# A block with latent attention, short convolution and routed experts on one core: who makes the three-way split of the normalised rows

## The chip, the cores and the metric

One Trainium2 chip, one of its cores. The metric is the device time of one execution of the program in microseconds (us); a kernel is given by the median of its runs. The profile is one more execution, recorded by the hardware profiler.

## The reference

One layer over 256 latent tokens of width 2048, with 256 context tokens beside them, all in float32. Cut to what matters:

```python
h_new = h_x + ga_x * merge_head_groups(o_mla, o_conv, p)        # attention and convolution, w_out
xf = modulated_norm(h_new, ffn_norm, sf_x, scf_x)               # (256, 2048)

s = sigmoid(xf @ w_router)                                      # 32 experts in 4 groups
idx, w = route(...)                                             # best 2 groups, best 4 experts, weights x 2.5
comb = sum(one_hot(idx, 32) * w[..., None], axis=1)
a = silu(xf @ w_exp_gate[e]) * (xf @ w_exp_up[e]) * comb[:, e]  # each expert e: 2048 -> 256
routed = sum_e a[e] @ w_exp_down[e]                             # 256 -> 2048
shared = (silu(xf @ w_sh_gate) * (xf @ w_sh_up)) @ w_sh_down    # 2048 -> 512 -> 2048
out = rmsnorm(h_new + gf_x * (routed + shared), final_norm)
```

The weights of the 32 experts are the greater part of what is read from memory.

## The kernel before, in words

Every engine has its own program, and all order between engines is written by hand with semaphores. Rows lie on 128 partitions as two tiles of 128 tokens (t = 0, 1). The stages follow each other: modulation vectors from `w_mod`, input projection, attention and convolution, output projection, the second norm, routing, twelve passes over the experts (`PASSES`), the last norm.

**The second norm and the split.** `xh` (ring slot 3, float32, 128 x 2 x 2048) holds the rows of `h_new` divided by their root mean square. TensorE transposes them (L1052, eight steps, `hT_full`) and ScalarE and VectorE bring them out as `hT`, which feeds the router and the shared expert. The experts take their tokens in another way: TensorE gathers them out of the rows by a product with a 0/1 matrix `pick` in bf16, and so that nothing of float32 is lost, the rows are split into three bf16 parts (`parts[0]`, `parts[1]`, `parts[2]`, in the tiles `qnT`, `hb` and `kq`):

- ScalarE copies `xh` to `parts[0]`, tile after tile (L1513, in the trace under its helper's line L1305, `split_act` 1 and 2), right behind the sigmoid of the router;
- VectorE takes it off, `xh = xh - parts[0]`, in place (L2089 to L2091, `split_ready` 1 and 2), behind the whole routing;
- ScalarE copies what is left to `parts[1]` (L1521 to L1523, `split_act` 3 and 4), behind the first activation of the shared gate (`shared_silu(0)`) and ahead of the second;
- VectorE writes `parts[2] = xh - parts[1]` (L2113 to L2115, `split_ready` 3 and 4), behind the picks of the first pass.

**The routing** on VectorE, L1973 to L2066, is a chain of some sixty small instructions on 128x8 to 128x128 values in SBUF, each waiting for the one before it by its own semaphore. It begins when ScalarE has the router's sigmoid (`rt_sig`). On the way it gives the mask of chosen experts (L2022, `mask_ready`), from which TensorE counts ranks (L1098 to L1103), and the table that TensorE sorts (L1105 to L1110); its result is `order`, the experts in order of their load (L2055, `order_ready`).

**TensorE** in that stretch: the router's product, `shared_up(0, 0)`, then the wait for `mask_ready`, the ranks, `shared_up(0, 1)` with the sorting in between, `shared_up(1, 0)`, ten of the sixteen steps of `shared_up(1, 1)`, then at L1114 the wait for `split_ready`, the first gather, and the rest of `shared_up(1, 1)`, with which `sh_up` stands at 2. All of its float32 matmuls run through one helper (L674).

**SyncE** issues all weight transfers. It cannot begin with the experts before `order_ready` (L586), as it reads the expert's number from `order`. A unit is half a ring slot, two transfers of gate and up weights (L544) or two of down weights (L549). Units 0 and 1 go to ring slot 5, 2 and 3 to slot 1, 4 and 5 to slot 3, 6 and 7 to slot 2 (`RING`, `PLACE`), and before a slot's first use SyncE waits in `first_room` (L558): for slot 3 until the split is done, as `xh` lies there (L562 and L563); for slot 2 until `sh_up` is 2 (L565). Unit 8 takes the place of unit 0, when TensorE is through with that (`unit_used`).

**GpSimd** (L622 to L668) adds up squares for the norms (L644), takes powers (L634) and, at the very end, multiplies the rows of the second tile with the last norm's gain (L666). Between the power of the second norm and the last norm it has nothing to do.

Of the kernel before, what the change touches and what calls it, by code (L numbers as in the profile page):

```python
# [110 lines left out]
def block_kernel(nc, x, c, ctx_in, c_ctx, w_mod, b_mod, attn_norm, w_in, q_a_norm, w_q_b, kv_a_norm, w_kv_b,  # L111
                 conv_w, o_norm_mla, o_norm_conv, w_out, ffn_norm, w_router, router_bias,
                 w_exp_gate, w_exp_up, w_exp_down, w_sh_gate, w_sh_up, w_sh_down, final_norm, consts, out):
    with ExitStack() as stack:
# [55 lines left out]
        xh = slot[3].rearrange("p (t d) -> p t d", t=2)  # L170
# [73 lines left out]
        def yparts_of(t):  # L244
            return yfirst if isinstance(t, int) and t == 0 else yparts

        parts = [qnT[:, :, :].rearrange("p h t -> p (h t)").bitcast(BF16).rearrange("p (t d) -> p t d", t=2),
                 hb[:, :, :], kq[:, :].bitcast(BF16).rearrange("p (t d) -> p t d", t=2)]
# [54 lines left out]
        split_act, split_ready = sem("split_act"), sem("split_ready")  # L303
# [73 lines left out]
        def _(sp):  # L377
# [180 lines left out]
            def first_room(s):  # L558
                if s == 1:
                    sp.wait_ge(sh_gate, 2)  # L560
                elif s == 3:
                    sp.wait_ge(hT_full, 8)  # L562
                    sp.wait_ge(split_ready, 4)  # L563
                elif s == 2:
                    sp.wait_ge(sh_up, 2)  # L565
                elif s == 4:
                    sp.wait_ge(sh_gate, 4)
                elif s == 0:
                    sp.wait_ge(sh_up, 4)
# [51 lines left out]
        @block.gpsimd  # L621
        def _(pool):  # L622
            nc.gpsimd.memset(csT[:, :, :], 0.0).then_inc(zeroed, 1)
            nc.gpsimd.memset(upad[:, :, :], 0.0).then_inc(zeroed, 1)
            nc.gpsimd.memset(yspare[:, :], 0.0).then_inc(zeroed, 1)
            nc.gpsimd.memset(tiny[:, 16:30], 0.0).then_inc(zeroed, 1)

            roots = [0]

            def power(v):  # L630

                roots[0] += 1
                pool.wait_ge(mean_sq, roots[0])
                nc.gpsimd.tensor_tensor(v, v, cst[:, C_HALF:C_HALF + 1].to_broadcast(list(v.shape)), ALU.pow)\  # L634
                    .then_inc(root, 1)

            pool.wait_ge(cst_in, 16)
            power(tiny[:, 8:10])
            power(tiny[:, 10:12])

            def add_squares(done):
                for k in range(1, 8):
                    pool.wait_ge(done, k + 1)
                    ins = nc.gpsimd.tensor_tensor(sqr[:, 0, :], sqr[:, 0, :], sqr[:, k, :], ALU.add)  # L644
                    ins.then_inc(sq_added, 1)
                    sq_steps[0] += 1
                    pool.wait_ge(sq_added, sq_steps[0])

            nc_add = nc.gpsimd.tensor_tensor
            pool.wait_ge(q_sq, 8)  # L650
            nc_add(q_squ[:, 0:2 * T], q_squ[:, 0:2 * T], q_squ[:, 2 * T:4 * T], ALU.add).then_inc(sq_added, 1)
            pool.wait_ge(sq_added, 1)
            nc_add(q_squ[:, 0:T], q_squ[:, 0:T], q_squ[:, T:2 * T], ALU.add).then_inc(sq_added, 1)
            pool.wait_ge(kv_sq, 2)
            nc_add(squ[:, 1024:1536], squ[:, 1024:1536], squ[:, 1536:2048], ALU.add).then_inc(sq_added, 1)
            pool.wait_ge(sq_added, 3)
            sq_steps = [3]
            add_squares(csq)
            add_squares(msq)

            power(stat[:, 10:12])

            pool.wait_ge(gain_in, 16)
            for n in range(4):
                pool.wait_ge(fin_h, 2 * n + 2)
                nc.gpsimd.tensor_tensor(gained[:, 512 * n:512 * n + 512], xres[:, 1, 512 * n:512 * n + 512],  # L666
                                        gainB[:, 512 * n:512 * n + 512], ALU.mult).then_inc(fin_gain, 1)
            power(stat[:, 14:16])  # L668
# [3 lines left out]
        def _(pe):  # L672
# [310 lines left out]
            for j in range(SLOTS):  # L983
                for n in (2 * j, 2 * j + 1):
# [3 lines left out]
                    for k in range(4):  # L988
                        ins = nc.tensor.transpose(ps[:, 2 + n % 2, 128 * k:128 * k + 128],  # L989
                                                  prob[n % 4][:, 128 * k:128 * k + 128], ident)  # L990
# [13 lines left out]
            for (n, half), (s, use) in zip(W_OUT, WO_USE):  # L1004
# [9 lines left out]
                if n == 3 and half == 0:  # L1014
                    for k in range(8):
                        ins = out_step(k, 0)
                    ins.then_inc(wo_full, 1)
                    for k in range(8):
                        ins = out_step(k, 1)
                    ins.then_inc(wo_full, 1)  # L1020
                    continue
                for k in range(8):
# [4 lines left out]
                    for t in range(2):  # L1027
                        ins = out_step(k, t)
# [14 lines left out]
            for b in range(8):  # L1043
# [5 lines left out]
                for j in range(2):  # L1049
                    for t in range(2):  # L1050
                        k = 2 * b + j
                        ins = nc.tensor.transpose(ps[:, b % 4, 256 * j + 128 * t:256 * j + 128 * t + 128],  # L1052
                                                  xh[:, t, 128 * k:128 * k + 128], ident)
# [4 lines left out]
            for k in range(KC):  # L1058
# [3 lines left out]
                ins = mm(ps[32 * q:32 * q + 32, 4, 0:T], wr[:, k, :], hT[:, k, :], k < 4, k >= 12)  # L1062
            ins.then_inc(rt_full, 1)
            pe.wait_ge(rt_copied, 1)
            for t in range(2):
                ins = mm(ps[:, 5, 32 * t:32 * t + 32], part[:, 0, 128 * t:128 * t + 128], sum4, True, True)
# [44 lines left out]
            shared_up(0, 1, range(10, KC))  # L1111
            shared_up(1, 0)
            shared_up(1, 1, range(0, 10))
            pe.wait_ge(split_ready, 4)  # L1114
            pe.wait_ge(sh_silu, 2)
            gather(0, (0, 1))
            shared_up(1, 1, range(10, KC))
# [170 lines left out]
            with pe.If(any_over > 0):  # L1288
                pe.wait_ge(fin_h, 8)
                for count, rank, room, most in OVER:  # L1290
                    with pe.Fori(0, count) as j:
                        extra = pe.value_load(more[0:1, bass.ds(j + (rank + M_OVER), 1)], min_val=0, max_val=most)
                        with pe.If(extra > 0):
                            with pe.Fori(0, extra):
                                t = pe.snap(passes, min_val=0, max_val=128)
# [322 lines left out]
        def _(ve):  # L1618
            V = nc.vector
# [113 lines left out]
            for s in range(SETS):  # L1733
# [7 lines left out]
                for k in range(4 * s, 4 * s + 4):  # L1741
                    if s < LATE:
                        ins = V.tensor_scalar(nT[:, k, 0:T], nT[:, k, 0:T], amul[:, k, 0:1], None, ALU.mult)
                    else:
                        ins = V.tensor_scalar(nT[:, k, 0:T], nT[:, k, 0:T], amul[:, k, 0:1], modT[:, k, 0:1], ALU.mult, ALU.add)
# [39 lines left out]
            for m in range(4):  # L1785
                ins = V.tensor_tensor(qaT[:, m, :], qaT[:, m, :], rowq, ALU.mult)
# [4 lines left out]
            for m in range(2):  # L1791
                ins = V.tensor_tensor(kvT[:, m, :], kvT[:, m, :], rowkv, ALU.mult)
# [170 lines left out]
            for b in range(1, 8, 2):  # L1963
                ve.wait_ge(hT_full, b + 1)
                for k in (2 * b, 2 * b + 1):
                    ins = V.tensor_scalar(hT[:, k, :], ps[:, b % 4, T * (k % 2):T * (k % 2) + T], amul2[:, k:k + 1],
                                          modT[:, 3 * KC + k, 0:1], ALU.mult, ALU.add)
# [7 lines left out]
            for t in range(2):  # L1975
                for g in range(NG):
                    ins = V.max(top8[:, 4 * t + g, :], sel[:, t, 8 * g:8 * g + 8])
# [26 lines left out]
            for t in range(2):  # L2004
                ins = V.max(top8[:, 8 + t, :], sel[:, t, :])
            link(ins)
            for t in range(2):
                last_ = top8[:, 8 + t, TOP_K - 1:TOP_K]
                V.tensor_scalar(mask[:, t, :], sel[:, t, :], last_, None, ALU.is_gt)
                ins = V.tensor_scalar(scan[:, 0, t, :], sel[:, t, :], last_, None, ALU.is_equal)  # L2010
# [16 lines left out]
            for t in range(2):  # L2027
                ins = V.tensor_scalar(tbl[:, 2 + t, :], comb[:, t, :], tiny[:, 126 + t:127 + t], ROUTED_SCALE, ALU.mult, ALU.mult)
# [57 lines left out]
                link(ins)  # L2086


            for t in range(2):  # L2089
                ve.wait_ge(split_act, t + 1)  # L2090
                V.tensor_tensor(xh[:, t, :], xh[:, t, :], parts[0][:, t, :], ALU.subtract).then_inc(split_ready, 1)  # L2091

            weights = comb[:, :, :].rearrange("p t r -> p (t r)")

            def picks(kind, m):
# [14 lines left out]
            ve.wait_ge(rank_ready, 1)  # L2110
            picks(*PASSES[0])
            weighted_picks(*PASSES[0])
            ve.wait_ge(split_act, 4)  # L2113
            for t in range(2):
                V.tensor_tensor(parts[2][:, t, :], xh[:, t, :], parts[1][:, t, :], ALU.subtract).then_inc(split_ready, 1)  # L2115

            def tokens_out(t, b):

# [110 lines left out]
            with ve.If(any_over > 0):  # L2229
# [3 lines left out]
                for count, rank, room, most in OVER:  # L2233
                    with ve.Fori(0, count) as j:
                        extra = ve.value_load(more[0:1, bass.ds(j + (rank + M_OVER), 1)], min_val=0, max_val=most)
                        with ve.If(extra > 0):
                            with ve.Fori(0, extra) as n:
                                t = ve.snap(passes, min_val=0, max_val=128)
# [14 lines left out]
                for n in range(4):  # L2253
                    ins = V.tensor_tensor(gained[:, 512 * n:512 * n + 512], xres[:, 1, 512 * n:512 * n + 512],
                                          gainB[:, 512 * n:512 * n + 512], ALU.mult)
# [32 lines left out]
```

## Time and profile before

| what | value |
|---|---|
| median of 3 runs | 1092.87 us (1092.33 to 1093.38) |
| the profiled execution, its own time | 1090.56 us |
| its span, from the first to the last instruction | 1088.6 us |
| mean granted clock of TensorE | 0.981 |
| busy: TensorE / VectorE / ScalarE / GpSimd | 1003.5 / 551.2 / 225.3 / 23.9 us |
| read from memory | 377.22 MB, 348 GB/s over the span |

How to read it: every row's time is in us from the start of the span, durations are in us where they aren't marked ns. Matmuls are pipelined, so that a busy TensorE is not a TensorE at its peak. "idle before" is what an engine stood before an instruction, with what ended it. The granted clock is 1.0 for 2.4 GHz and 0.5 for 1.2 GHz. Engines: PE is TensorE, PEld its weight load, DVE VectorE, ACT ScalarE, POOL GpSimd, SP SyncE, and SPq SyncE's queue, where it issues transfers.

### The profile page before, as it was taken

Reading aid. Unit: us, or ns where it says so; the run is one execution under the profiler, and the core shown is the slowest. Engines: PE = TensorE matmul, PEld = TensorE weight load, DVE = VectorE, ACT = ScalarE, POOL = GpSimd, SP = SyncE. Lnnn points to the kernel's source line nnn. Section 1 sums busy time; section 2 is a strip of 40 time slices with the busy share of each in tenths; the row PEclk is TensorE's granted clock in tenths of the full one; section 3 lists DMA queues with packets and bytes.
Section 4 is the critical chain, followed back from the end, with each engine's and each line's share of the span. In section 5 each row is a group of like instructions: output and inputs, shape, how many; then the busy total and the mean of one; then the engine's idle time right before and its main releaser. Section 6 shows DMA issues by size and latency. Waiting matters only on the chain.

```text
span 1088.6 us, 15430 instructions
## 1 busy us (share of the span) xinstructions
PE 1003.5 (92%) x5980; PEld 558.5 (51%) x6003; DVE 551.2 (51%) x1088; ACT 225.3 (21%) x453; POOL 23.9 (2%) x33
## 2 busy tenths in 40 slices
PE   3999999999999899999999999979899898998985
PEld 2544488888875355444585554433343343343421
DVE  3100387775765674885472426534346344445434
ACT  5311020000002471000420303311222213213213
POOL 1000010000002001000000000000000000000002
PEclk9999999999999999999999999998899898999998
DMA  9999999999874747998659999999999999999995
GB/s 357 392 389 390 364 337 364 377 363 328 289 280 155 270 139 246 387 326 306 225 176 387 405 409 407 408 408 407 409 409 406 408 407 409 409 407 409 409 407 200
DMA packets 158653, 380.39 MB, mean 349 GB/s; under 512 B 10530, under 2 KB 44144, under 8 KB 157424
## 3 DMA queue, kind: packets, MB, share of 16 engines
q1 hardware_dynamic: 158576, 379.35, 92.6%
q8 instruction: 50, 0.82, 0.3%
q14 instruction: 27, 0.22, 0.1%
HBM read 377.22 MB, written 2.10 MB: 348 GB/s over the span
## 4 chain that ended last, share of the span: by engine, by line
PE 69%; DMA 13%; SPq 8%; DVE 5%; issue 2%; ACT 2%; ACTq 0%; POOL 0%; DVEq 0%; POOLq 0%
PE ps L674 67%; DMA ring<-in_w_exp_down 9%; SPq L549 5%; DMA ring<-in_w_mod 3%; SPq L544 2%; DVE part L1687 2%; DMA qkv<-in_w_mod 1%; SPq L555 1%; DMA ring<-in_w_exp_up 1%; DVE xres L2169 1%; PE ps L989 0%; DVE tiny L1881 0%; PE ps L756 0%; ACT nreg L1500 0%; ACT ring L1493 0%
## 5 line engine op out<-in xcount | busy, mean ns | idle before, releaser
L674 PE MATMUL ps<-nreg,ring 128*128 128x256 f32 (+2 forms) x1312 | 304.7, 396 | 2.3 <-issue 1.3
L674 PEld LDWEIGHTS ps<-nreg,ring 128*128 128x128 f32 (+1 forms) x1312 | 242.8, 189 | 61.8 <-issue 28.6
L1687 DVE SCALAR_TENSOR_TENSOR part<-ring,csT,part 128x512 f32<-128x512 f32 x232 | 174.7, 753 | 11.4 <-DMA ring<-in_w_mod 0.9
L674 PE MATMUL ps<-ring,nreg 128*32 128x512 f32 (+1 forms) x1344 | 173.4, 599 | 3.5 <-DMA ring<-in_w_exp_up 3.5
L674 PE MATMUL ps<-ring,conv 128*32 128x512 f32 (+2 forms) x688 | 106.0, 673 | 23.0 <-DMA ring<-in_w_exp_down 22.9
L674 PE MATMUL ps<-ring 128*128 128x512 f32 x256 | 110.7, 592 | 0.0
L674 PEld LDWEIGHTS ps<-ring,nreg 128*32 128x32 f32 (+1 forms) x1344 | 48.6, 114 | 111.1 <-issue 111.0
L2169 DVE TENSOR_TENSOR xres<-xres,ps 128x512 f32<-128x512 f32 x96 | 62.0, 683 | 42.9 <-PE ps L674 42.9
L674 PEld LDWEIGHTS ps<-ring 128*128 128x128 f32 x256 | 48.6, 190 | 60.4 <-issue 60.0
L674 PEld LDWEIGHTS ps<-ring,conv 128*32 128x32 f32 (+2 forms) x688 | 30.3, 127 | 89.6 <-issue 85.3
L674 PE MATMUL ps<-pick,qnT 128*128 128x128 bf16 x384 | 67.0, 220 | 2.1 <-DMA ring<-in_w_exp_up 2.1
L674 PE MATMUL ps<-pick,hb 128*128 128x128 bf16 x384 | 66.7, 219 | 0.0
L674 PE MATMUL ps<-pick,kq 128*128 128x128 bf16 x384 | 66.7, 219 | 0.0
L674 PE MATMUL ps<-nreg,conv 128*128 128x512 bf16 x207 | 53.3, 379 | 10.9 <-DVE xres L2169 8.7
L2122 DVE TENSOR_SCALAR nreg<-ps,amul,modT 128x128 f32<-128x128 f32 x96 | 32.8, 405 | 43.9 <-PE ps L674 43.9
L674 PEld LDWEIGHTS ps<-pick,qnT 128*128 128x128 bf16 x384 | 37.5, 98 | 24.2 <-issue 22.8
L2150 DVE TENSOR_TENSOR nreg<-ps,qkv 128x512 f32<-128x512 f32 x44 | 30.2, 687 | 37.4 <-PE ps L674 37.4
L1665 DVE TENSOR_REDUCE modT<-ps 128x8 f32<-128x32 f32 x8 | 1.5, 192 | 90.3 <-PE ps L689 90.3
L2141 DVE SCALAR_TENSOR_TENSOR conv<-ps,tiny,conv 128x256 f32<-128x256 f32 x12 | 5.8, 484 | 73.4 <-ACT conv L1542 73.4
L674 PEld LDWEIGHTS ps<-nreg,conv 128*128 128x128 bf16 x228 | 19.9, 97 | 38.8 <-issue 21.7
L1532 ACT ACTIVATE nreg<-ps,modT,amul 128x128 f32<-128x128 f32 x96 | 35.9, 458 | 14.6 <-PE ps L674 14.6
L674 PEld LDWEIGHTS ps<-pick,hb 128*128 128x128 bf16 x384 | 37.6, 98 | 1.5
(287 smaller groups left out, 853.1 us busy)
## 6 DMA issues: line engine op xcount, KB each, us to landing
ring<-in_w_mod SPq DMA_DIRECT2D x78, 1024.0 KB, 11.0
ring<-in_w_exp_gate SPq DMA_DIRECT2D x128, 512.0 KB, 13.1
ring<-in_w_exp_up SPq DMA_DIRECT2D x128, 512.0 KB, 15.1
ring<-in_w_exp_down SPq DMA_DIRECT2D x128, 512.0 KB, 14.2
ring<-in_w_in SPq DMA_DIRECT2D x12, 2048.0 KB, 12.6
ring<-in_w_out SPq DMA_DIRECT2D x8, 2048.0 KB, 10.2
ring<-in_w_mod SPq DMA_DIRECT2D x3, 2048.0 KB, 17.8
ring<-in_w_in SPq DMA_DIRECT2D x3, 1664.0 KB, 16.4
```

Of the source, the lines that this page charges most:

```text
L544: sp.dma_start(unit(n)[:, 1024 * g:1024 * g + 1024], src[:, bass.ds(e, 1), q, :].rearrange("p a x -> p (a x)")).then_inc(unit_in[PLACE[n]] ...
L549: sp.dma_start(unit(n)[:, 1024 * k:1024 * k + 1024], wd[:, bass.ds(e, 1), k, 1024 * h:1024 * h + 1024].rearrange("p a x -> p (a x)"))\
L555: sp.dma_start(unit(n)[:, 1024 * c:1024 * c + 1024].rearrange("p (c n) -> p c n", c=2), sd[:, 2 * c:2 * c + 2, 512 * m:512 * m + 512]).the ...
L674: return nc.tensor.matmul(o, l, r, start=start, stop=stop)
L1532: ins = nc.scalar.activation(xg[:, k, :], ps[:, b % 2, 128 * j:128 * j + 128], ACT.Identity, bias=modT[:, 3 * KC + k, 0:1], scale=amul2[:, ...
L1665: V.tensor_reduce(modT[:, bass.ds(4 * g, 4), :], ps[:, bank, :].rearrange("p (c q r) -> p c r q", c=4, q=4)[:, :, 0:2, :], AX.X, ALU.add)\
L1687: ins = V.scalar_tensor_tensor(out=out_, in0=w_, scalar=scale, in1=acc_, op0=ALU.mult, op1=ALU.add)
L2122: ins = V.tensor_scalar(xg[:, k, :], ps[:, b % 2, 128 * j:128 * j + 128], amul2[:, k:k + 1], modT[:, 3 * KC + k, 0:1], ALU.mult, ALU.add)
L2141: V.scalar_tensor_tensor(out=act[:, 1, :], in0=ps[:, 2, FF:2 * FF], scalar=slot_weight, in1=act[:, 0, :], op0=ALU.mult, op1=ALU.mult).then ...
L2150: V.tensor_tensor(ylast[n] if last else ygate[:, n % 2, :], ps[:, 4 + n % 2, :], gfB[:, 512 * n:512 * n + 512], ALU.mult)\
L2169: V.tensor_tensor(xres[:, h, cols], xres[:, h, cols], ps[:, ((6, 0)[q % 2] if last else 6) + h, :], ALU.add)\
```

## The change

The first two subtractions of the split go from VectorE, where they stood behind the routing, to GpSimd, where they stand behind the power of the second norm and ahead of the wait for the last norm's gain. Each waits for ScalarE's first part of its tile, as before. VectorE's last two subtractions wait for ScalarE's second part tile by tile and give one signal together, behind the second; `split_ready` now ends at 3, for which TensorE and SyncE wait.

```diff
@@ SyncE, first_room
                     sp.wait_ge(hT_full, 8)
-                    sp.wait_ge(split_ready, 4)
+                    sp.wait_ge(split_ready, 3)
@@ GpSimd
             power(stat[:, 10:12])
+
+            for t in range(2):
+                pool.wait_ge(split_act, t + 1)
+                nc.gpsimd.tensor_tensor(xh[:, t, :], xh[:, t, :], parts[0][:, t, :], ALU.subtract).then_inc(split_ready, 1)
 
             pool.wait_ge(gain_in, 16)
@@ TensorE, ahead of the first gather
-            pe.wait_ge(split_ready, 4)
+            pe.wait_ge(split_ready, 3)
@@ VectorE, behind the routing
-            for t in range(2):
-                ve.wait_ge(split_act, t + 1)
-                V.tensor_tensor(xh[:, t, :], xh[:, t, :], parts[0][:, t, :], ALU.subtract).then_inc(split_ready, 1)
-
             weights = comb[:, :, :].rearrange("p t r -> p (t r)")
@@ VectorE, behind the picks of the first pass
-            ve.wait_ge(split_act, 4)
             for t in range(2):
-                V.tensor_tensor(parts[2][:, t, :], xh[:, t, :], parts[1][:, t, :], ALU.subtract).then_inc(split_ready, 1)
+                ve.wait_ge(split_act, t + 3)
+                ins = V.tensor_tensor(parts[2][:, t, :], xh[:, t, :], parts[1][:, t, :], ALU.subtract)
+            ins.then_inc(split_ready, 1)
```

## Rows read from the trace of the kernel before

**Rows 1.** The page: the chain's shares by line; issues of one kind (KB each)
```profile
PE ps L674 67%; DMA ring<-in_w_exp_down 9%; SPq L549 5%; DMA ring<-in_w_mod 3%; SPq L544 2%; DVE part L1687 2%; DMA qkv<-in_w_mod 1%; SPq L555 1%; DMA ring<-in_w_exp_up 1%; DVE xres L2169 1%; PE ps L989 0%; DVE tiny L1881 0%; PE ps L756 0%; ACT nreg L1500 0%; ACT ring L1493 0%
...
ring<-in_w_exp_gate SPq DMA_DIRECT2D x128, 512.0 KB, 13.1
```

**Rows 2.** The chain in order of time, behind the routing (start, us, what)
```profile
553.99 24.07 PE ps L674 x164
...
578.63 6.49 DMA ring<-in_w_exp_up
```

**Rows 3.** Busy time by stretch; last three columns: granted clock, DMA share, GB/s
```profile
569.00:571.00 2.00, 2.00 (x38) 2.00 (x37) 0.00 (x0) 0.44 (x2) 0.00 (x0) 1.00 0.89 242
...
577.00:585.00 8.00, 6.26 (x70) 2.54 (x62) 0.00 (x0) 1.78 (x5) 0.00 (x0) 1.00 1.02 407
...
717.00:1060.00 343.00, 308.01 (x2340) 129.74 (x2348) 155.04 (x328) 71.57 (x152) 0.00 (x0) 0.95 1.03 408
```

**Rows 4.** The timeline of SyncE's queue: the issues for units 0, 4 and 6
```profile
556.47 0.37 SPq L544 DMA_DIRECT2D ring<-in_w_exp_gate  x1
...
568.39 0.33 SPq L544 DMA_DIRECT2D ring<-in_w_exp_gate  x1
...
574.61 0.33 SPq L544 DMA_DIRECT2D ring<-in_w_exp_gate  x1
```

**Rows 5.** The timeline of VectorE: the four subtractions of the split
```profile
556.74 4.49 DVE L2091 TENSOR_TENSOR ring<-ring,qnT 128x2048 f32<-128x2048 f32 x2
...
563.30 4.50 DVE L2115 TENSOR_TENSOR kq<-ring,hb 128x2048 bf16<-128x2048 f32 x2
```

**Rows 6.** The timeline of TensorE: the ranks, and the first gather's first matmul
```profile
549.04 1.30 PE L674 MATMUL ps<-rtmp,cst 128*128 128x32 f32 x10 [0.42 <-DVE rtmp L2022]
...
568.95 0.22 PE L674 MATMUL ps<-pick,qnT 128*128 128x128 bf16 x1
```

**Rows 7.** GpSimd's instructions by line (ns, min/median/max; first and last start)
```profile
L644 POOL TENSOR_TENSOR nreg<-nreg x14: 724/726/1269, 331.6 to 415.7; 128x256 f32<-128x256 f32 x14
...
L666 POOL TENSOR_TENSOR nreg<-xres,nreg x4: 1263/1273/1277, 1072.9 to 1078.3; 128x512 f32<-128x512 f32 x4
```

**Rows 8.** The timeline of ScalarE: the first part of the first tile
```profile
541.80 1.90 ACT L1305 ACTIVATE qnT<-ring 128x2048 bf16<-128x2048 f32 x1
```

**Rows 9.** The timelines of GpSimd and of VectorE, 345 to 349 us
```profile
345.64 1.27 POOL L644 TENSOR_TENSOR nreg<-nreg 128x256 f32<-128x256 f32 x1 [2.71 <-ACT nreg L1429]
...
346.99 1.26 POOL L644 TENSOR_TENSOR nreg<-nreg 128x256 f32<-128x256 f32 x1
...
345.58 0.75 DVE L1687 SCALAR_TENSOR_TENSOR part<-ring,csT,part 128x512 f32<-128x512 f32 x1
...
347.70 1.10 DVE L1687 SCALAR_TENSOR_TENSOR part<-ring,csT,part 128x512 f32<-128x512 f32 x1
```

**Rows 10.** The timelines of GpSimd and of VectorE, 335 to 337 us
```profile
335.35 1.53 POOL L644 TENSOR_TENSOR nreg<-nreg 128x256 f32<-128x256 f32 x2 [3.05 <-ACT nreg L1429]
...
336.02 0.69 DVE L1866 COPY ring<-ps 128x512 f32<-128x512 f32 x1 [2.19 <-PE ps L674]
```

**Rows 11.** The timeline of VectorE in the routing
```profile
544.49 0.23 DVE L1996 TENSOR_TENSOR rtmp<-rtmp,tiny 128x64 f32<-128x64 f32 x1
544.75 0.23 DVE L1999 TENSOR_TENSOR rtmp<-rtmp,tiny 128x64 f32<-128x64 f32 x1
```

**Rows 12.** Busy time by stretch, columns as above, behind a stall of TensorE
```profile
734.00:736.00 2.00, 1.52 (x8) 0.46 (x12) 0.00 (x0) 0.00 (x0) 0.00 (x0) 0.50 1.03 412
```

**Rows 13.** The timeline of TensorE: groups of 32 matmuls, without and behind stalls
```profile
586.79 3.64 PE L674 MATMUL ps<-ring,nreg 128*32 128x512 f32 x32
...
734.48 6.58 PE L674 MATMUL ps<-ring,conv 128*32 128x512 f32 x32 [4.15 <-DMA ring<-in_w_exp_down]
...
912.85 6.15 PE L674 MATMUL ps<-ring,conv 128*32 128x512 f32 x32 [4.13 <-DMA ring<-in_w_exp_down]
...
1055.10 5.00 PE L674 MATMUL ps<-ring,nreg 128*32 128x512 f32 x32 [3.24 <-DMA ring<-in_w_exp_up]
```

## The prediction

> **What bounds the kernel now.** I read the chain of waits first. Its summary gives TensorE most of the span and the expert weights' transfers and their issues most of the rest [rows 1]. In order of time the chain shows what matters here: up to 549 us it runs through VectorE's small routing instructions, then through TensorE alone (its last and longest piece is the 24.07 us from 553.99), then through one weight transfer, issued at 578.63 and landed at 585.12 [rows 2]. The split of the normalised rows is not on it.
>
> The table by stretch comes second. From 577 us to 1060 us the weights move without a break at 407 and 408 GB/s [rows 3]. So what sets the end is when that unbroken stream begins, and each microsecond by which the start is put off is paid at the end. Before it there is a dip, 242 GB/s from 569 to 571 us [rows 3].
>
> Third, the queue of SyncE [rows 4]. The order of the experts is known only now, so its first issue for them is at 556.47 us. It issues units 0 to 3, stands until ring slot 3 is free, which shows in unit 4's issue at 568.39, and again until slot 2 is, with unit 6's at 574.61. Slot 3 holds the rows being split; its release is VectorE's last subtraction, which ends at 567.80 [rows 5]. Slot 2 is released by TensorE's second shared up-projection. TensorE too asks for the split, ahead of its first gather, but it starts that at 568.95 without having stood [rows 2, 6], so there the split is 1.1 us early.
>
> **The change part by part. Taken off VectorE:** two subtractions, 4.49 us together [rows 5], that stand ahead of the picks. They stood in nobody's way but slot 3's: with picks at 556.8 us in place of 561.1 and ScalarE's second parts long done, the last two subtractions end at 567.80 - 4.4 = 563.4 us. SyncE then issues units 4 and 5 some 4.4 us earlier. What is late next is slot 2, at 574.61 as before, because TensorE gates it. Six units are 12 transfers of 512 KB [rows 1], 6.3 MB, at 407 GB/s 15.5 us; begun at about 558 us they are in by 573.5 to 574.5 us. The transfers then stand idle until unit 6 is under way. The dip is worth (407 - 242) x 2 us = 0.33 MB, 0.8 us; nearly all of it comes back as idle time ahead of unit 6. I take a gain of 0.2 us, between 0 and 0.8.
>
> **The merged signal and VectorE's new waits** (for ScalarE's third part, then its fourth) cost nothing: ScalarE has finished both by about 555 us (below), 3 us before VectorE asks, and SyncE and TensorE used only the last of the four counts. ScalarE's second activation of the shared gate stands behind its waits for the split and is done earlier than now. On GpSimd nothing is queued behind the new pair until the gain of the last norm, whose first instruction starts at 1072.92 us [rows 7].
>
> **Put on GpSimd:** two subtractions of 128x2048. Its additions take 0.726 us for 256 columns and its products 1.273 us for 512 (medians, [rows 7]), so 0.547 us more for 256 more, and for 2048 columns 0.726 + 7 x 0.547 = 4.55 us; the pair takes 9.1 us. They start when ScalarE's first part is done, at 541.80 + 1.90 = 543.70 us [rows 8], a tenth later by the signal, 543.8 us, and would end at about 552.9 us. ScalarE's second parts are copies of the same size, 1.9 us each, so both are there at 554.9 us. By itself all of this is hidden: it runs beside the routing on VectorE, from 541.9 to 556.8 us.
>
> **What it runs beside is the price.** Now a collision of the two engines in this trace [rows 9]. GpSimd starts an addition of 256 columns at 345.64 us while VectorE is in an instruction with two SBUF operands (345.58 + 0.75); it takes 1.27 us, not 0.73. The next one, from 346.99, again in the middle of such an instruction, takes 1.26. And it ends at 348.25: the VectorE instruction that starts at 347.70 takes 1.10 us in place of 0.75, ending 0.55 us after GpSimd's. So each waits until the other is through, in both directions. GpSimd also got in ahead of a VectorE instruction that was next in line without a wait, so a busy VectorE does not starve it. Where VectorE reads PSUM and at most one SBUF operand, nothing happens: two GpSimd additions take their usual 1.53 us from 335.35 and so does a copy of 0.69 us beside them [rows 10].
>
> The routing is full of the bad kind: the product at L1996, the sum at L1999, five L2017, L2018, L2021, L2022. L1996 starts at 544.49 us [rows 11], 0.7 us after GpSimd took its first subtraction. It is then held until 543.8 + 4.55 = 548.35 us and ends at about 548.5. GpSimd's second subtraction has been ready since 545.6, takes over, needs 4.4 us more, and holds L1999 to 552.9 us, which ends at 553.1 against 544.98 now. **The routing chain is 8.1 us late.** The bounds are 0 (no hold when a small instruction meets a large one) and 9.1 us (both whole); between them the collision in rows 9 shows only a hold of 0.35 us, but against an addition of 0.73 us, and its end follows GpSimd's end. I take the whole hold for that reason.
>
> The Trainium skill, in "SBUF — State Buffer", section "Who interferes with whom", states that a VectorE instruction with two SBUF inputs contends with a GpSimd instruction that reads SBUF and that the loser fully blocks for the whole instruction. By that rule the sum is the one given here; by the 0.35 us of the row taken as a fixed price for each GpSimd instruction the chain would be 0.7 us late. The same section has who started first decide who blocks, and the trace agrees [rows 9].
>
> **TensorE.** It already waits 0.42 us for the mask, with 549.04 us as the start of the ranks [rows 6]. It now stands from 548.6 to about 557.1 us, 8.5 us. What does its clock do? In this trace it stood 4.15 us before 734.48 us; the granted clock was 0.50, that is 1.2 GHz, from 734 to 736 us [rows 12], and 32 matmuls took 6.58 us. As many of that size at full clock take 3.64 us [rows 13], so 2.9 us were lost. The four stalls of 4.1 to 4.2 us, of which the first and the last are shown, lost 2.5 to 3.0 us, 2.7 on average; one of 3.24 us lost 1.4 [rows 13]. A stall of 8.5 us should cost no less: 2.7 us, bounds 1.4 and 3.0. There it was hidden by the stream; here it comes before the stream, in a stretch where TensorE never stands, and its matmuls give the ranks, the order and slot 2. It is paid in full.
>
> **The sum.** 8.1 + 2.7 - 0.2 = +10.6 us. Against the profiled execution, 1090.56 us (span 1088.6), that is 1101.2 us. The profiled execution is 2.3 us under the median of the runs shown, 1092.87 us; a new median should sit on 1092.87 + 10.6 = **1103.5 us**, and that is the forecast. (About 0.2%, 2.2 us, is what a measurement of this kernel can tell from no change.)
>
> **A, the small instructions slip past.** If GpSimd's hold is short (0.35 us for each of its instructions) or VectorE is only slowed by 1.10/0.75 on some 2 us of contending work, the mask is 0.7 to 1.0 us late, TensorE stands under 1.5 us and keeps its clock, and 0 to 0.8 us comes back from the dip. The time is 1092.87 - 0.8 + 0 to + 1.0, so 1092.1 to 1093.9 us: not slower. For it: the trace has no long GpSimd instruction against routing-sized ones. Against it: the end of the held instruction follows GpSimd's. It decides from a mask that is less than 0.8 us late. 14%.
> **B, held once.** VectorE runs on between the two subtractions long enough to hand over the mask (it needs 4.3 us from L1999 to L2022), and only the first holds it. The delay is 548.35 - 544.49 = 3.9 us, TensorE stands 4.3 us and loses 1.4 to 2.9 us: 1092.87 + 3.9 + 2.5 - 0.2 = 1099.1 us. Against it: GpSimd got in ahead of the next instruction in line [rows 9]. 12%.
> **C, the full hold, the clock stays.** 1092.87 + 8.1 - 0.2 = 1100.8 us. Every stall of 3.2 us or more that the weights cause here lost the clock. 6%.
> **D, GpSimd is dearer than its additions**, since one operand is bf16 and its rows are all f32. At 6 us each the delay grows by 2.9 us: 1106.4 us. VectorE does the same subtraction in 2.25 us [rows 5], half of what I give GpSimd. 8%.
> That the split isn't done earlier can be left aside: the order of the queues says it is.
>
> **How the numbers follow.** The full hold with the clock's fall has 60%; its own range is 1101 to 1105.5 us. To leave out no more than 2 in 10 the range takes in B and C below and the nearer half of D above: 1097 to 1107 us. What is left out is A, 14%, and the tails. Slower by over 0.2% is everything but A: 86%. Of A most is within 0.2%: 13%; faster by over 0.2% would need more than the dip closed and no hold at all: 1%.
>
> **What would show it.** In the profile of the changed kernel: two GpSimd rows of some 4.5 us each from 543.8 us on, beside L1996; one or two routing instructions of VectorE with two SBUF operands recorded as 4 us long; the ranks on TensorE starting near 557 us with a wait for VectorE of 8.5 us; a granted clock of 0.5 for some 5 us after; SyncE's first expert issue near 567.4 us, not 556.5; the issue for slot 3 some 7.5 us after the first, where it is 12 us now; the issue for slot 2 18 us after it, as now. The forecast is wrong if the routing instructions keep their 0.2 us while GpSimd is busy, if the second subtraction does not follow the first directly, or if the clock stays at 2.4 GHz. If the mask is late and the end isn't, the stream had slack that I have not seen.

## The result, and the profile after

The changed kernel takes 1102.43 us (median of 4 runs, 1102.41 to 1105.34), the kernel before 1093.12 us beside it. The ratio is 1.0087, with a 95% interval of 1.0073 to 1.0101: 8.0 to 11.0 us slower. The profiled execution took 1102.45 us, its span is 1100.3 us. Lines of the changed kernel are up to four higher than before: L1997, L1999, L2000 and L2026 are L1993, L1995, L1996 and L2022, and the matmul helper L674 is L678.

The chain of waits in order of time is where to look first (start, us, what):

```profile
543.69 0.20 DVE tiny L1995
543.91 3.81 DVE tiny L1997
547.74 4.00 DVE tiny L1999
551.76 0.24 DVE rtmp L2000
...
556.31 7.38 PE ps L678 x26
...
563.81 24.07 PE ps L678 x164
...
588.45 6.68 DMA ring<-in_w_exp_up
...
595.38 9.67 PE ps L678 x69
```

Two instructions of the group mask, on eight numbers for each partition, are on the chain with 3.8 and 4.0 us. Before, each took 0.17 us:

```profile
544.08 0.17 DVE L1993 TENSOR_SCALAR tiny<-tiny 128x8 f32<-128x8 f32 x1
544.28 0.17 DVE L1995 TENSOR_SCALAR tiny<-tiny 128x8 f32<-128x8 f32 x1
```

In place of the 24.07 us from 553.99 [rows 2] stand the same 24.07 us from 563.81.

The timelines of VectorE and of GpSimd show who held them:

```profile
541.76 0.23 DVE L1978 TENSOR_TENSOR rtmp<-rtmp,rb 128x64 f32<-128x64 f32 x1 [1.16 <-ACT rtmp L1512]
...
543.91 3.80 DVE L1997 TENSOR_SCALAR tiny<-tiny 128x8 f32<-128x8 f32 x1
547.74 3.98 DVE L1999 TENSOR_SCALAR tiny<-tiny 128x8 f32<-128x8 f32 x1
551.76 0.23 DVE L2000 TENSOR_TENSOR rtmp<-rtmp,tiny 128x64 f32<-128x64 f32 x1
```

```profile
543.61 8.09 POOL L665 TENSOR_TENSOR ring<-ring,qnT 128x2048 f32<-128x2048 f32 x2 [11.85 <-ACT qnT L1309]
```

GpSimd's pair runs from 543.61 to 551.70. The first held instruction comes free at 547.71, when the first subtraction is done, the second at 551.72, with the second. Then everything has its old duration (L2000, which was L1996: 0.23 us, as in [rows 11]).

TensorE's timeline, to set beside the ranks at 549.04 in [rows 6]:

```profile
556.31 2.34 PE L678 MATMUL ps<-rtmp,cst 128*128 128x32 f32 x10 [7.85 <-DVE rtmp L2026]
558.47 5.23 PE L678 MATMUL ps<-nreg,ring 128*128 128x256 f32 x16
```

The wait for the mask is 7.85 us where it was 0.42, and the ranks take 2.34 us where they took 1.30. The table by stretch says why (last three columns: granted clock, DMA share, GB/s):

```profile
549.00:551.00 2.00, 0.00 (x0) 0.00 (x0) 2.00 (x1) 1.68 (x1) 2.00 (x1) 1.00 0.00 0
551.00:553.00 2.00, 0.00 (x0) 0.00 (x0) 1.86 (x8) 1.27 (x1) 0.70 (x1) 0.58 0.00 0
...
559.00:561.00 2.00, 2.00 (x6) 1.60 (x5) 1.79 (x10) 0.00 (x0) 0.00 (x0) 0.50 0.00 0
561.00:563.00 2.00, 2.00 (x9) 1.67 (x9) 0.33 (x2) 0.00 (x0) 0.00 (x0) 0.86 0.01 4
...
582.00:586.00 4.00, 4.00 (x31) 2.26 (x33) 1.44 (x5) 0.00 (x0) 0.00 (x0) 1.00 0.65 229
...
588.00:590.00 2.00, 2.00 (x33) 1.53 (x34) 0.00 (x0) 0.69 (x2) 0.00 (x0) 1.00 0.93 291
...
596.00:1070.00 474.00, 433.93 (x3424) 197.60 (x3447) 214.82 (x469) 98.85 (x211) 0.00 (x0) 0.97 1.03 406
```

The granted clock falls during the stall (0.58 from 551 to 553 us), so the ranks begin at 1.2 GHz, and it is back near 562 us. Before, the weights' stream had two dips: the one at 569 to 571 us ahead of unit 4 [rows 3], and a second ahead of unit 6, which neither the rows nor the prediction show:

```profile
575.00:577.00 2.00, 2.00 (x26) 0.55 (x20) 0.00 (x0) 0.00 (x0) 0.00 (x0) 1.00 0.87 240
```

Now the first is gone, and the second is longer, 229 GB/s from 582 to 586 us, with 291 GB/s once more from 588 to 590. From 596 us on the stream runs at 406 GB/s, as it ran before at 407 and 408. SyncE's queue, with the issues for units 0, 4 and 6 [rows 4]:

```profile
566.29 0.37 SPq L544 DMA_DIRECT2D ring<-in_w_exp_gate  x1
...
573.94 0.33 SPq L544 DMA_DIRECT2D ring<-in_w_exp_gate  x1
...
584.42 0.33 SPq L544 DMA_DIRECT2D ring<-in_w_exp_gate  x1
```

**The account.** The routing began 0.17 us earlier in this execution (541.76 us) than in that of before (541.93), so 0.17 us is added to each difference. The ranks: 556.31 - 549.04 + 0.17 = 7.4 us late. The first issue for the experts: 566.29 - 556.47 + 0.17 = 10.0 us late; the 2.6 us in between are the clock's (1.04 in the ranks, and 1.53 in the sixteen matmuls behind them, 5.23 against 3.70 us). Unit 6's issue: 584.42 - 574.61 + 0.17 = 10.0 us. TensorE's third stage of the first pass, which waits for unit 8, is at 595.38 against 585.36: 10.2 us. The medians differ by 9.3 us. (The profiled execution of before lay 2.6 us under the median of 1093.12 us, so the two spans differ by more, 11.7 us. What is over 10.2 us arises behind this stretch; I put it down to the scatter of single executions, which for the kernel before lie up to 6.5 us apart, 1090.48 to 1096.97 us in the runs beside e_room.)

### The profile page after: what moved, and what is told of

It is laid out like the page before. It is cut to its first block, busy times and chain, and to the rows that moved or that the text cites. A ratio compares the mean times of both kernels' runs of the same rounds, so it can differ in the third digit from the quotient of the medians.

```text
span 1100.3 us, 15430 instructions
## 1 busy us (share of the span) xinstructions
PE 1005.7 (91%) x5980; PEld 561.1 (51%) x6003; DVE 554.3 (50%) x1086; ACT 225.1 (20%) x453; POOL 31.9 (3%) x35
## 4 chain that ended last, share of the span: by engine, by line
PE 67%; DMA 12%; SPq 11%; DVE 6%; issue 3%; ACT 2%; ACTq 0%; POOL 0%; DVEq 0%; POOLq 0%
PE ps L678 65%; DMA ring<-in_w_exp_down 6%; SPq L544 5%; SPq L549 4%; DMA ring<-in_w_mod 3%; DVE part L1691 2%; DMA ring<-in_w_exp_up 2%; DMA qkv<-in_w_mod 1%; DVE xres L2170 1%; PE ps L993 0%; DVE tiny L1885 0%; DVE tiny L1999 0%; DVE tiny L1997 0%; PE ps L760 0%; ACT nreg L1504 0%
## 5 line engine op out<-in xcount | busy, mean ns | idle before, releaser
L678 PE MATMUL ps<-nreg,ring 128*128 128x256 f32 (+2 forms) x1312 | 306.2, 398 | 2.4 <-issue 1.4
L678 PEld LDWEIGHTS ps<-nreg,ring 128*128 128x128 f32 (+1 forms) x1312 | 243.9, 190 | 62.4 <-issue 28.7
L678 PE MATMUL ps<-ring,nreg 128*32 128x512 f32 (+1 forms) x1344 | 174.3, 602 | 4.3 <-DMA ring<-in_w_exp_up 4.0
L678 PE MATMUL ps<-ring,conv 128*32 128x512 f32 (+2 forms) x688 | 104.4, 663 | 20.8 <-DMA ring<-in_w_exp_down 20.8
L678 PE MATMUL ps<-ring 128*128 128x512 f32 x256 | 110.7, 592 | 0.0
L678 PEld LDWEIGHTS ps<-ring,nreg 128*32 128x32 f32 (+1 forms) x1344 | 49.0, 115 | 112.5 <-issue 112.5
L678 PEld LDWEIGHTS ps<-ring 128*128 128x128 f32 x256 | 48.6, 190 | 60.4 <-issue 60.0
L678 PEld LDWEIGHTS ps<-ring,conv 128*32 128x32 f32 (+2 forms) x688 | 30.3, 125 | 85.9 <-issue 81.7
L678 PE MATMUL ps<-pick,qnT 128*128 128x128 bf16 x384 | 67.8, 221 | 2.3 <-DMA ring<-in_w_exp_up 2.3
L678 PE MATMUL ps<-pick,kq 128*128 128x128 bf16 x384 | 67.6, 221 | 0.0
L678 PE MATMUL ps<-pick,hb 128*128 128x128 bf16 x384 | 67.6, 220 | 0.0
L678 PE MATMUL ps<-nreg,conv 128*128 128x512 bf16 x207 | 53.3, 379 | 13.9 <-DVE xres L2170 8.7
L678 PEld LDWEIGHTS ps<-pick,qnT 128*128 128x128 bf16 x384 | 37.8, 98 | 24.0 <-issue 22.7
L678 PEld LDWEIGHTS ps<-nreg,conv 128*128 128x128 bf16 x228 | 19.9, 97 | 41.8 <-issue 24.7
L678 PEld LDWEIGHTS ps<-pick,hb 128*128 128x128 bf16 x384 | 37.9, 99 | 1.5
```

The lines of the kernel that those rows point to most:

```text
L678: return nc.tensor.matmul(o, l, r, start=start, stop=stop)
```

## The experiments

The theory: GpSimd holds the routing on VectorE, because both want the same way into SBUF; TensorE's stall for the mask then costs its clock; both are paid because the experts' stream can't begin without the order. Rivals: GpSimd is slow, or the new signals cost something; the clock's fall is hidden; only two SBUF operands contend.

**Which VectorE instructions are held** (m_ports). A kernel of its own: GpSimd's subtraction against eleven kinds of VectorE instructions, each round begun by a reduction out of PSUM:

```diff
+ G.memset(flag[:, :], 0.0).then_inc(go, 1)
+ G.tensor_tensor(big[:, :], big[:, :], half[:, :], ALU.subtract).then_inc(pool_done, 1)
...
+ link(V.tensor_reduce(lead[:, :], ps[:, 0, :], AX.X, ALU.add))
+ link(kind())
+ link(kind())
+ ve.wait_ge(pool_done, n + 4)
+ kind().then_inc(dve_done, 1)
```

> Leaves the whole block out: it only sets GpSimd's subtraction of 128x2048 (float32 less bf16) against small VectorE instructions of eleven kinds, two of each behind a reduction out of PSUM, three rounds a kind. Theory 1 (a shared pair of ports, held for the whole GpSimd instruction): kinds with one float32 SBUF operand that copy or use a constant (128x8 and 128x64 tensor_scalar, copy) and kinds with two SBUF operands (tensor_tensor, scalar_tensor_tensor) are held once per GpSimd instruction for what is left of it, about 3 us; reductions, the max and those that read PSUM keep 0.2 us. Theory 2, that of the prediction (only two SBUF operands are held): the tensor_scalar and copy kinds keep 0.2 us too. Theory 3 (a slow-down in proportion): every kind that touches SBUF is some 1.5 times longer and none is over 0.5 us. GpSimd alone: 4.0 us for float32 less bf16 as in the changed kernel, and for float32 less float32 4.0 us if its price is linear with less per column than 256 and 512 columns show, 4.5 us if bf16 is what makes it cheaper.

Groups of instructions of that kernel (busy, mean ns of one). Of the eleven executions of a kind (two ahead of the rounds, three in each of the three rounds) three met GpSimd first, so a mean of 1019 ns is three times 3.2 us among eight times 0.2 us:

```profile
L103 POOL TENSOR_TENSOR big<-big,half 128x2048 f32<-128x2048 f32 x33 | 133.8, 4056 | 0.0
...
L70 DVE SCALAR_TENSOR_TENSOR dst<-src 128x64 f32<-128x64 f32 x11 | 12.3, 1116 | 0.4
L52 DVE TENSOR_SCALAR dst<-src 128x32 f32<-128x32 f32 x11 | 11.8, 1073 | 0.4
L67 DVE TENSOR_TENSOR dst<-src 128x64 f32<-128x64 f32 x11 | 11.8, 1073 | 0.4
L55 DVE COPY dst<-src 128x32 f32<-128x32 f32 x11 | 11.3, 1030 | 0.4
L49 DVE TENSOR_SCALAR dst<-src 128x64 f32<-128x64 f32 x11 | 11.2, 1020 | 0.4
L46 DVE TENSOR_SCALAR dst<-src 128x8 f32<-128x8 f32 x11 | 11.2, 1019 | 10.5 <-POOL big L98 10.2
L94 POOL TENSOR_TENSOR big<-big 128x2048 f32<-128x2048 f32 x1 | 4.5, 4495 | 12.4 <-DVE ps L113 12.4
...
L73 DVE TENSOR_TENSOR dst<-ps,src 128x64 f32<-128x64 f32 x11 | 2.5, 224 | 8.9 <-POOL big L103 8.6
L61 DVE TENSOR_REDUCE dst<-src 128x1 f32<-128x64 f32 x11 | 2.4, 220 | 8.9 <-POOL big L103 8.6
L64 DVE MAX8 dst<-src 128x8 f32<-128x32 f32 x11 | 2.1, 195 | 9.1 <-POOL big L103 8.8
L58 DVE RECIPROCAL dst<-src 128x2 f32<-128x2 f32 x11 | 1.8, 166 | 9.2 <-POOL big L103 9.0
```

Theory 1 stands. Held are the tensor_scalar kinds and the copy, with one SBUF operand, and the kinds with two; the reduction, the max, the reciprocal and the two kinds that read PSUM keep their 0.2 us. Neither the prediction's narrower rule (theory 2) nor a slow-down in proportion (theory 3) fits. GpSimd's own time is 4.06 us with bf16 as second operand and 4.50 us with float32.

The Trainium skill, in "SBUF — State Buffer", section "Who interferes with whom", names both classes: two SBUF inputs against a GpSimd instruction that reads SBUF, and copy, cast and tensor_scalar where they run in a two-port mode. The trace agrees, with 3.80 and 3.98 us for two tensor_scalar instructions of 128x8.

**The same work behind the routing** (e_late).

```diff
             power(stat[:, 10:12])
+            pool.wait_ge(rank_ready, 1)
             for t in range(2):
```

> The changed kernel with GpSimd's two subtractions put behind the routing (they wait for rank_ready). Theory (the cost is what they run beside): the ranks start near 549.0 us again with a wait of 0.4 us, the clock stays at 1.0, and the time is that of before within a microsecond or so, 1092.5 to 1094.5 us, though the split ends later, at about 569.5 us, because the picks and the last subtractions now meet GpSimd. Rival (GpSimd's slowness or the new order of the signals costs by itself): still 1099 us or more.

Ratio 1.0027 (1.0009 to 1.0045), 3.0 us slower than before and 6 us faster than the change. The ranks start at 548.79 behind a wait of 0.42 us, and the clock doesn't fall. So GpSimd's slowness and the signals are not what costs 9 us. But 3.0 us stay, and 1096.24 us is 1.7 us over the expectation, by something that the timeline of VectorE shows:

```profile
556.60 8.79 DVE L2100 TENSOR_SCALAR pick<-cst,crow 128x64 bf16<-128x64 f32 x6
565.31 1.36 DVE L2107 TENSOR_SCALAR conv<-cst,crow,comb 128x64 f32<-128x64 f32 x6
566.58 4.49 DVE L2116 TENSOR_TENSOR kq<-ring,hb 128x2048 bf16<-128x2048 f32 x2
```

The picks are tensor_scalar instructions too. Six of them take 8.79 us, not 1.00, as both of GpSimd's subtractions hold them; the split ends at 571.07 us, and now TensorE does stand for it ahead of the first gather: its first expert stage is 2.4 us late. The release of slot 3 waits for the same split, so unit 4 is issued at 571.65 us, 3.5 us later than before, and the stream stands. In the 30 us from the first issue for the experts on it moves less than before (first line: before; second: e_late):

```profile
556.47:586.47 30.00, 27.89 (x229) 20.24 (x228) 13.43 (x24) 7.39 (x12) 0.00 (x0) 1.00 0.96 350
556.22:586.22 30.00, 27.01 (x209) 19.02 (x207) 16.90 (x22) 7.37 (x12) 8.10 (x2) 1.00 0.83 311
```

That is 1.2 MB, by estimate 2.9 us at 407 GB/s, and about what the run loses. (In e_signal below, which is as fast as before, the same 30 us show 340 GB/s, so 10 GB/s of this are scatter.)

**One subtraction on GpSimd, one on VectorE** (e_one).

```diff
-            for t in range(2):
+            for t in range(1):
                 pool.wait_ge(split_act, t + 1)
...
+            ve.wait_ge(split_ready, 1)
+            ve.wait_ge(split_act, 2)
+            V.tensor_tensor(xh[:, 1, :], xh[:, 1, :], parts[0][:, 1, :], ALU.subtract).then_inc(split_ready, 1)
```

> The changed kernel with only the first tile's subtraction on GpSimd, the second on VectorE behind the routing. Theory: one hold of 3.8 us, the ranks 3.7 us late, TensorE stands some 4.1 us and loses 1.4 to 2.9 us by its clock: before + 6.0, 1099.1 us (1098 to 1100.3). Rival (the second hold alone is what makes TensorE lose its clock, a stall of 4 us right behind dense work does not): before + 3.7, 1096.8 us.

Ratio 1.0063 (1.0048 to 1.0078), 6.9 us. One hold of 3.80 us, and TensorE's timeline:

```profile
552.50 2.35 PE L678 MATMUL ps<-rtmp,cst 128*128 128x32 f32 x10 [4.04 <-DVE rtmp L2026]
554.66 5.94 PE L678 MATMUL ps<-nreg,ring 128*128 128x256 f32 x16
```

The stall is half as long and the clock costs no less: 1.05 us in the ranks (2.35 against 1.30) and 2.24 us in the sixteen matmuls behind them (5.94 against 3.70). The holds add up, 3.6 us here and 7.4 in the change; the clock costs 3.3 us already behind a stall of 4.0 us, and the rival, that such a stall leaves it alone, falls.

**The clock's part by itself** (e_keep).

```diff
             shared_up(0, 0)
+            keep_busy(2, 9)
             pe.wait_ge(mask_ready, 1)
```

> The changed kernel with nine matmuls of 128x512 without use on TensorE behind the gate's first product, 0.86 us each, 7.7 us, so that it is busy while it waits for the mask. Theory (2.5 us of the loss is the clock): the granted clock stays at 1.0 from 549 to 569 us, the ranks start near 556.3 us as in the changed kernel, the order is known 2.5 us earlier, and the time is 2.5 us under the changed kernel's, 1099.9 us. Rival (the clock's fall is hidden): 1102.4 us.

Ratio 1.0053 (1.0032 to 1.0075), 1099.15 us, 3.3 us under the change as first measured; the two intervals (3.5 to 8.2 us and 8.0 to 11.0 us over before) just meet, so the size is better read from the trace. The routing is held for 3.79 and 3.99 us as in the change, but

```profile
556.86 1.30 PE L678 MATMUL ps<-rtmp,cst 128*128 128x32 f32 x10
558.00 3.70 PE L678 MATMUL ps<-nreg,ring 128*128 128x256 f32 x16
```

the ranks and the matmuls behind them have their old durations, the granted clock is 1.00 from 549 to 563 us, and the first issue for the experts is at 564.29 in place of 566.29, in an execution whose routing began 0.55 us later: 2.55 us.

**The delay without GpSimd** (e_inline). VectorE does both subtractions where the change holds it, and GpSimd's pair is taken out:

```diff
+            for t in range(2):
+                ve.wait_ge(split_act, t + 1)
+                V.tensor_tensor(xh[:, t, :], xh[:, t, :], parts[0][:, t, :], ALU.subtract).then_inc(split_ready, 1)
             link(V.tensor_scalar(tiny[:, 112:120], tiny[:, 104:112], 1.5, -BIG, ALU.is_gt, ALU.mult))
...
```

> No subtraction on GpSimd: VectorE does the first two inside the routing, at the place where the changed kernel holds it (ahead of the first tensor_scalar of the group mask). Theory (what costs is that the routing is late, whoever makes it so): the routing is late by 4.3 us (two subtractions and the wait for ScalarE's second part), TensorE stands 4.7 us and loses 2 to 2.9 us by its clock, before + 6.8, 1099.9 us (1098.5 to 1101). Rival (something of GpSimd's own, such as its signals): before + 0 to 2.

Ratio 1.0065 (1.0043 to 1.0086), 7.1 us; a stall of 4.81 us, then 2.34 us for the ranks and 4.95 us for the sixteen matmuls. The routing's delay is enough to explain such a loss, whoever causes it: 4.4 us late, and 2.3 us for the clock. And doing the work itself, in the worst place, makes VectorE's routing only 4.4 us late, where GpSimd beside it makes it 7.4 us late.

**Shorter holds** (e_chop). Each of GpSimd's subtractions in four pieces of 512 columns:

```diff
-                nc.gpsimd.tensor_tensor(xh[:, t, :], xh[:, t, :], parts[0][:, t, :], ALU.subtract).then_inc(split_ready, 1)
+                for cols in (slice(512 * n, 512 * n + 512) for n in range(4)):
+                    ins = nc.gpsimd.tensor_tensor(xh[:, t, cols], xh[:, t, cols], parts[0][:, t, cols], ALU.subtract)
+                ins.then_inc(split_ready, 1)
```

> The changed kernel with each of GpSimd's subtractions cut into four of 512 columns. Theory (a hold lasts for one GpSimd instruction, and GpSimd gets in again at once): eight contending VectorE instructions are held for about 1.1 us each, and as each piece has its own start the sum is no smaller, 7.5 to 9.5 us: the ranks near 557 us and 1102 to 1104 us. Rival (the shorter hold lets the routing run through between the pieces): the routing is held by less than half, and the time is under 1098 us.

Ratio 1.0097 (1.0082 to 1.0113), 1104.78 us, 0.8 us over the expectation. The ranks are 6.7 us late, and the clock costs 3.5 us behind a stall of 7.14. The timeline of VectorE, with the first four of eight held instructions:

```profile
544.23 0.88 DVE L1999 TENSOR_SCALAR tiny<-tiny 128x8 f32<-128x8 f32 x1
545.14 1.08 DVE L2001 TENSOR_SCALAR tiny<-tiny 128x8 f32<-128x8 f32 x1
546.26 1.13 DVE L2002 TENSOR_TENSOR rtmp<-rtmp,tiny 128x64 f32<-128x64 f32 x1
547.42 1.08 DVE L2005 TENSOR_TENSOR rtmp<-rtmp,tiny 128x64 f32<-128x64 f32 x1
```

Eight pieces hold eight instructions, one each (the other four 0.71 to 1.20 us in place of some 0.23), and GpSimd takes 8.95 us for all. VectorE gets exactly one contending instruction through between two of GpSimd's. Shorter pieces are no remedy while GpSimd has the next one ready.

**The other part of the change alone** (e_signal), the merged signal and the waits tile by tile on the kernel before:

```diff
-            ve.wait_ge(split_act, 4)
             for t in range(2):
-                V.tensor_tensor(parts[2][:, t, :], xh[:, t, :], parts[1][:, t, :], ALU.subtract).then_inc(split_ready, 1)
+                ve.wait_ge(split_act, t + 3)
+                ins = V.tensor_tensor(parts[2][:, t, :], xh[:, t, :], parts[1][:, t, :], ALU.subtract)
+            ins.then_inc(split_ready, 1)
...
```

> The kernel before with only the last two subtractions' new waits and their one signal. Theory: nothing waits for the signals in between, so no difference: within 0.5 us of before. Rival (the signal between two subtractions costs VectorE something, or its lack delays slot 3): over 1 us either way.

Ratio 0.9999 (0.9987 to 1.0010): nothing.

**Slot 2's release earlier** (e_room), and with it a split fitted into VectorE's gaps (e_gaps):

```diff
-            shared_up(1, 1, range(0, 10))
+            shared_up(1, 1)
             pe.wait_ge(split_ready, 4)
             pe.wait_ge(sh_silu, 2)
             gather(0, (0, 1))
-            shared_up(1, 1, range(10, KC))
```

```diff
+            ve.wait_ge(split_act, 1)
+            V.tensor_tensor(xh[:, 0, 0:768], xh[:, 0, 0:768], parts[0][:, 0, 0:768], ALU.subtract)
             ve.wait_ge(sort_full, 1)
...
+            V.tensor_tensor(xh[:, 0, 768:1536], xh[:, 0, 768:1536], parts[0][:, 0, 768:1536], ALU.subtract)
             ve.wait_ge(sort_full, 2)
...
```

> The kernel before with the first gather behind the whole of shared_up(1, 1), so that slot 2 is released 2.7 us earlier (unit 6 issued at 571.9, not 574.6 us). Theory (the end follows the beginning of the unbroken stream): the dip at 575 to 577 us, 240 GB/s, closes; it is worth (407 - 240) x 2 us, 0.8 us: before - 0.7, within a measurement's reach only just. Rival (TensorE alone sets the pace up to 578 us and unit 8's release after it): no difference.

> No subtraction on GpSimd. The first gather behind the whole shared up-projection, as in the run on slot 2's release, and three quarters of the first tile's subtraction in the two gaps of 1.0 us in which VectorE waits for TensorE's sorting (768 columns, about 0.9 us, each); the rest behind the routing. Theory: the order is known when it was, the split ends 1.6 us earlier, slot 3 is released at 566.8 us and slot 2 at 571.8, and the weights' stream is a little fuller: before - 1.5 us, 1091.6 us (1090.5 to 1093). Rival (the earlier split has no worth behind slot 2's): as the run with the gather moved alone, before - 1.6 as measured, or worse if the pieces put off the order.

The ratios are 0.9985 (0.9972 to 0.9998) and 0.9986 (0.9976 to 0.9997): both are some 1.6 us faster than before, and so faster than the change too, and the intervals only just exclude no difference. Unit 6 is issued at 573.39 and 572.13 us, with a routing that began 1.5 and 0.3 us later than in the execution of before: 2.8 us earlier than there in both, as meant. In e_room the dip ahead of unit 6 is nearly closed (373 GB/s from 576 to 578 us), but the one ahead of unit 4 stays:

```profile
570.00:572.00 2.00, 2.00 (x11) 1.74 (x11) 0.00 (x0) 0.00 (x0) 0.00 (x0) 1.00 0.48 143
572.00:574.00 2.00, 2.00 (x23) 1.78 (x22) 0.00 (x0) 0.00 (x0) 0.00 (x0) 1.00 1.01 406
```

and in e_gaps, where slot 3 is released 1.6 us earlier as well, it is filled (374 GB/s from 570 to 576 us) with no further gain. That the stream's beginning has some worth is likely; how the 1.6 us come about isn't settled by these two: e_room's interval, 0.2 to 3.1 us faster, also holds the 0.7 us expected.

**The change again** (e_change2), unaltered, on the chip of e_chop and e_gaps.

> The changed kernel as it is, on the chip of the two beside it and with more runs. Expected from its first measurement: before + 9.5 us, 1102.5 us, and the same rows: two tensor_scalar instructions of 3.8 and 4.0 us in the routing, a stall of TensorE of 7.9 us.

Ratio 1.0085 (1.0071 to 1.0100), with 3.80 and 3.98 us in the routing and a stall of 7.84 us. The ranks take 2.34 and the sixteen matmuls 5.72 us, so that here the clock cost 3.1 us, in the first profile 2.6.

**Side by side.** That the end follows the first issue for the experts can be read across the runs. The delay of that issue against before, with the start of the routing taken off, and what the run lost (ratio times 1093 us):

| run | first issue late, us | lost, us |
|---|---|---|
| change | 10.0 | 9.5 |
| e_change2 | 10.5 | 9.3 |
| e_chop | 10.2 | 10.6 |
| e_keep | 7.4 | 5.8 |
| e_one | 6.9 | 6.9 |
| e_inline | 6.7 | 7.1 |

The losses are known to some 1.5 to 2.4 us either way (95% intervals), and every delay lies within the interval of its loss. Only e_late loses without such a delay, by the stream's break behind the first issue.

## Why the prediction was right, and where it was off

The forecast was 1103.5 us, with 1097 to 1107, and slower with 86%. Its case, the full hold and the clock's fall, is what happened. By its steps:

- **What bounds the kernel** held. The split's part of the time is not on the chain, and a delay of 10.0 us in the first issue for the experts came out as 9.3 us in the medians.
- **Which instructions are held** was wrong in detail. The prediction took only instructions with two SBUF operands for contending, and so named L1996 and L1999 (now L2000 and L2003). It passed over L1993 and L1995, which stand ahead of them and have one operand. Those two were held, and L1996 never was. It made little difference only because contending instructions stand close together there; m_ports shows the class. That the sum came out near the measured time in spite of this step is luck.
- **The size of the hold** was given as 8.1 us and was 7.4. The term behind it was GpSimd's time, 4.55 us for one subtraction by its float32 rows against 4.05. What it has that they don't is the bf16 operand, which makes it cheaper (4.06 against 4.50 us in m_ports). Rival D had expected the opposite. With GpSimd's own 4.05 us and the instructions that the prediction named, the delay would have been 7.1 us; the other 0.3 us are L2000 and L2003, which had still to run behind the held ones. So the two misses worked against each other.
- **GpSimd in the gap** held: it took the second hold at once, and rival B (held once) fell. e_one shows what B would have cost, 6.9 us, where B's working had 6.2.
- **TensorE's clock** was 2.7 us in the sum and 2.6 in the trace. Its bounds, 1.4 to 3.0, were a little tight: over the runs with a stall it cost 2.3 to 3.5 us. Rival C (clock stays) fell; e_keep made its case by hand.
- **The dip** was to give back 0.2 us and took about 0.2, so this small term had the wrong sign: between unit 6's issue and the stage that waits for unit 8 the delay grew from 10.0 to 10.2 us. The prediction counted one dip and let the unbroken stream begin at 577 us, but passed over the second one, 240 GB/s from 575 to 577 us; it was there, ahead of unit 6, that the gain of the first was lost. That slot 2 is next in line behind slot 3 was right: unit 4 is issued 7.7 us after unit 0 (forecast 7.5), unit 6 18.1 us after it (forecast 18), and the stream idles before unit 6.
- **The merged signal at nothing** held (e_signal).
- **Rival A** (small instructions slip past) fell: instructions of 0.17 us are held for 3.8 us.

## What to carry to other kernels

GpSimd is not a free second VectorE. Ahead of moving work to it, list what VectorE does in the same microseconds, and count tensor_scalar and copy from SBUF to SBUF among what contends, and not only what has two SBUF operands. A long GpSimd instruction cost a chain of small VectorE instructions nearly its whole length here (7.4 of 8.1 us), and cutting it up does not help while the next piece is ready.

Work with slack belongs where its partner on the shared way is idle or works out of PSUM. If one engine's chain gates a dense engine such as TensorE, price the clock as well: here stalls of 4 to 5 us cost 2.3 and 3.3 us by it, and those of 7 to 8 us 2.6 to 3.5 us.

## What the runs showed of the hardware that was not expected

- A tensor_scalar of 128x8 float32 waits 3.8 us for GpSimd like a large one, while a reciprocal of 128x2, a reduction of 128x64 and a max of 128x32, all from SBUF, do not wait (0.17, 0.22 and 0.20 us beside a GpSimd subtraction of 4.06 us).
- GpSimd subtracts 2048 columns in 4.06 us if the second operand is bf16, and in 4.50 us if it is float32.
- Between two GpSimd instructions that follow each other, VectorE gets one contending instruction through and no second (eight holds for eight pieces in e_chop).
- The clock's fall cost 2.6 us behind a stall of 7.85 us, 3.1 behind one of 7.84, 3.5 behind one of 7.14, 2.3 behind one of 4.81 and 3.3 behind one of 4.04: the length of the stall doesn't order them.
